# One decoder layer on eight cores: the second norm from early sums, a conv tap moved to ScalarE, a value block's low half in quarters and its block moved ahead of a conditioning product

## The chip, the cores and the metric

The kernel runs on all 8 cores of one Trainium2 chip, the same program on each with its own data. The time is device microseconds of the slowest core, from launch to end, and a kernel's time is the median over its runs. Engines: TensorE (PE, its weight loads PEld), VectorE (DVE), ScalarE (ACT), GpSimd (POOL), SyncE (SP, which only issues loads and stores here).

## What is computed

One step of a hybrid decoder layer for a prompt of 512 tokens and 8 decode tokens, in float32:

```python
mod = silu(c) @ w_ada + b_ada          # shift, scale, gate for both halves
h = rms_norm(x, g_pre_mix) * (1 + scale_m) + shift_m
u, q, k, v, z_pool, z_att = split(h @ w_in)
mix = (sigmoid(z_pool) * pool(u) + sigmoid(z_att) * attention(q, k, v)) @ w_out
x = x + gate_m * rms_norm(mix, g_post_mix)
h = rms_norm(x, g_pre_ffn) * (1 + scale_f) + shift_f
hc = b_conv + sum_j (conv_hist ++ h @ w_up)[j:j+T] * w_conv[j]     # width 3
a, b = split(hc)
x = x + gate_f * rms_norm((gelu(a) * b) @ w_down, g_post_ffn)
```

The attention has three head groups with dilations 1, 4 and 16; the outputs hold also the new keys, values and states.

## The kernel before, in words

Each core owns 64 prompt tokens, two halo tokens ahead of them and one decode token: 67 rows (`M`), 65 without the halo (`MO`). Keys and values of all 512 prompt tokens are computed on each core. Weights stream from HBM in blocks of one megabyte (128 x 2048 floats) into raw buffers. Most blocks are split into a high and a low half so that a float32 product becomes three faster ones: ScalarE copies the block rounded (`w_hi`, line 601), VectorE subtracts it (`w_lo`, line 815), TensorE multiplies high by high, low by high and high by low (`rows_times`, lines 1094 to 1102). The conditioning blocks (`ada`) and the decode token's value products (`dec_rows`, line 1127) use the raw block.

The order is written out by hand. `steps()` (line 79) lists all steps; every engine walks that list and issues its part of each step, in order. Splits run ahead of the list (`follower`, `AHEAD`: two blocks by default). `LOADS` is the list of loads in SyncE's order, with two blocks moved by hand (lines 159 to 163); each block takes the raw buffer that was used longest ago, and SyncE waits in order until the buffer's last reader is done: for a split block VectorE's low half, for a value block also the decode products (line 520).

Around the change:

- Start. `stats`, the products `ada` 0 and 2 with their folds, then step `h` 0: for eight pieces (four channel tiles by two column halves) ScalarE writes the high part of the modulated h and VectorE the low part (lines 903 to 915). VectorE makes the first block's low half inside this loop, behind the fourth piece (`if q == 4`). Then `ada` 1, two row blocks of V(1,0) (`v_blocks`, line 1103), folds 1 and 3 with `ada` 3, `h` 1, and in `rest` the decode products of V(1,0), which free the buffer for V(1,1).
- Norm. Each half of `out` is squared and summed on ScalarE (line 755). In step `norm` VectorE turns the sums into an inverse root r (`row_root`, line 828, with a square root on ScalarE, line 609, and four small operations), forms t = mix * r * gain and x + t per half (lines 1013, 1016), ScalarE squares the new x per half (line 766), a second inverse root follows, VectorE scales x (line 1021), TensorE transposes it in eight pieces (line 1341), VectorE modulates it (1032 to 1042) and makes its low part (1046), and `up` begins. The table load for the square root stands in step `out` 0 (line 759), and the split of the first `up` block comes in the step behind it.
- FFN. Eleven pairs of `up` blocks; two steps behind each pair TensorE transposes (`huT`), ScalarE applies the newest conv tap with the bias to 64 own tokens (line 785), and VectorE (`conv`) does the decode token's newest tap (1057), adds its history (1059) and the two older taps (1061, 1066). Then GELU on ScalarE, the product on GpSimd (589 to 593), eleven `down` blocks.
- End. Two squares, a root, and per half one operation for root and gain and one for the sum with x (lines 1074, 1076), then the stores (561, 562).

Of the kernel before, what the change touches and what calls it, by code (L numbers as in the profile page):

```python
# [5 lines left out]
F32 = mybir.dt.float32  # L6
# [6 lines left out]
P = 128  # L13
# [65 lines left out]
def steps():  # L79


    s = [("stats",), ("ada", 0), ("fold", 0), ("ada", 2), ("fold", 2), ("h", 0), ("ada", 1), ("V", 1, 0), ("fold", 1), ("ada", 3), ("fold", 3), ("h", 1)]
# [80 lines left out]
LOADS.insert(LOADS.index(("ada", NADA - 1)), ("own", "up", 0, 0))  # L163
# [124 lines left out]
def program(nc, ins, outs):  # L288
    with ExitStack() as ctx:
# [63 lines left out]
        nrm, ssum = new("nrm", [6]), new("ssum", [6])  # L353
# [39 lines left out]
        x_rows, t_rows, xn_rows = (late(n, [D]) for n in ("x_rows", "t_rows", "xn_rows"))  # L393

# [16 lines left out]
        mean_ready, rooted = sem("mean_ready"), sem("rooted")  # L411
        gates_done, modulated, hi_ready, lo_ready = (sem(x) for x in ("gates_done", "modulated", "hi_ready", "lo_ready"))
# [160 lines left out]
        def _(pool):  # L573
# [9 lines left out]
            mark(pool.tensor_tensor(hsc[:, :], hsc[:, :], hsc_t[:, :], ALU.add))  # L583
            mine()
            pool.tensor_tensor(hsc[:, :], hsc[:, :], vec[:, V_BC:V_BC + 2 * FT], ALU.add).then_inc(hsc_ready, 1)
# [10 lines left out]
        def _(act):  # L596
# [6 lines left out]
            def root(n, x, y):  # L603
                if n == 1:
                    for j in range(2):
                        freed(act, ("stats", j))
                else:
                    act.wait_ge(mean_ready, n - 1)
                act.activation(y, x, ACT.Sqrt).then_inc(rooted, 1)

            ahead = follower(split)
            for i, st in enumerate(STEPS):
# [137 lines left out]
                if kind == "own" and st[1] == "out" and st[3] == 1:  # L750
                    n = st[2]
                    b = full(act, st[:3])
                    if n:
                        act.wait_ge(summed, n)
                    act.activation(xn_rows[0:M, 0:512], b[0:M, :], ACT.Square, accum_out=ssum[0:M, n:n + 1]).then_inc(summed, 1)
                    if n == 0:
                        act.wait_ge(ones_set, 1)

                        act.activation(seed[:, 0:1], ones[:, 0:1], ACT.Sqrt)
                if kind == "norm":  # L760
                    root(2, nrm[0:M, 0:1], nrm[0:M, 1:2])
                    ahead(i)
                    for h in range(2):
                        act.wait_ge(updated, h + 1)
                        act.wait_ge(summed, 2 + h)
                        act.activation(xn_rows[0:M, 0:512], x_rows[0:M, 512 * h:512 * h + 512], ACT.Square,
                                       accum_out=ssum[0:M, 2 + h:3 + h]).then_inc(summed, 1)
# [719 lines left out]
```

## Time and profile before

| what | value |
|---|---|
| median of 2 runs | 450.76 us (450.58 to 450.93) |
| the profiled execution's own time | 449.92 us |
| its span, slowest core (core 2) | 447.5 us |
| spans of the cores | 440.1 to 447.5 us |
| TensorE, VectorE, ScalarE, GpSimd busy | 88%, 60%, 52%, 8% of the span |
| mean granted TensorE clock, core 2 | 0.957 |
| moved by DMA | 121.73 MB, mean 272 GB/s |

The busy share of TensorE is an average: a busy matmul engine is not one at its peak, and in several stages it waits. The span runs from the first to the last instruction of the slowest core; the time holds some 2.4 us more.

### The profile page before, as it was taken

Reading aid. Unit: us, or ns where it says so; the run is one execution under the profiler, and the core shown is the slowest. Engines: PE = TensorE matmul, PEld = TensorE weight load, DVE = VectorE, ACT = ScalarE, POOL = GpSimd, SP = SyncE. Lnnn points to the kernel's source line nnn. Section 1 sums busy time; section 2 is a strip of 40 time slices with the busy share of each in tenths; the row PEclk is TensorE's granted clock in tenths of the full one; section 3 lists DMA queues with packets and bytes.
Section 4 is the critical chain, followed back from the end, with each engine's and each line's share of the span. In section 5 each row is a group of like instructions: output and inputs, shape, how many; then the busy total and the mean of one; then the engine's idle time right before and its main releaser. Section 6 shows DMA issues by size and latency. Waiting matters only on the chain.

```text
span 447.5 us, 6136 instructions; the slowest of 8 cores (440.1 to 447.5 us)
## 1 busy us (share of the span) xinstructions
PE 394.7 (88%) x2360; PEld 265.1 (59%) x2360; DVE 268.8 (60%) x437; ACT 233.9 (52%) x288; POOL 36.1 (8%) x42
## 2 busy tenths in 40 slices
PE   1968989899999999999989989997849889999993
PEld 0625656587986887765755659763325555555551
DVE  1177463434324122234687784698568899999983
ACT  3444553635124213144747535773475898898751
POOL 0000000000000000000000000000000333433800
PEclk9955999999999999999999999998969999999998
DMA  8999299999998999994999988699999999999501
GB/s 212 334 343 322 99 248 248 307 302 278 298 284 259 304 298 299 270 317 156 289 250 277 305 246 320 207 316 321 347 313 338 343 332 316 320 324 316 198 2 24
DMA packets 17970, 121.73 MB, mean 272 GB/s; under 512 B 3035, under 2 KB 3419, under 8 KB 4723
## 3 DMA queue, kind: packets, MB, share of 16 engines
q1 hardware_dynamic: 17154, 119.75, 86.8%
q10 hardware_dynamic: 788, 1.60, 1.1%
q8 instruction: 19, 0.31, 0.3%
q14 instruction: 9, 0.07, 0.1%
HBM read 120.13 MB, written 12.28 MB: 296 GB/s over the span
## 4 chain that ended last, share of the span: by engine, by line
PE 51%; DVE 15%; DMA 12%; issue 10%; ACT 9%; SPq 2%; POOL 1%; DVEq 0%; ACTq 0%; POOLq 0%
PE bank L1196 10%; PE bank L1099 10%; PE bank L1100 9%; PE bank L1101 9%; DMA raw<-in_w_v 8%; DVE w_lo L815 7%; ACT w_hi L601 5%; DMA raw<-in_w_ada 5%; PE bank L1170 2%; PE bank L1295 2%; PE bank L1269 2%; PE bank L1184 1%; DVE cv L1061 1%; DVE S L948 1%; ACT cv L785 1%
## 5 line engine op out<-in xcount | busy, mean ns | idle before, releaser
L815 DVE TENSOR_TENSOR w_lo<-raw,w_hi 128x2048 fp32r<-128x2048 f32 x73 | 166.8, 2296 | 103.1 <-ACT w_hi L601 102.8
L601 ACT ACTIVATE w_hi<-raw 128x2048 fp32r<-128x2048 f32 x73 | 139.7, 1915 | 66.1 <-DMA raw<-in_w_k 17.9
L1099 PE MATMUL bank<-w_hi,h_hi 128*67 128x512 f32 (+1 forms) x168 | 70.6, 420 | 11.8 <-DVE w_lo L815 8.7
L1101 PE MATMUL bank<-w_hi,h_lo 128*67 128x512 f32 (+1 forms) x168 | 68.2, 406 | 0.0
L1100 PE MATMUL bank<-w_lo,h_hi 128*67 128x512 f32 (+1 forms) x168 | 68.0, 405 | 0.0
L589 POOL TENSOR_TENSOR gT_hi<-gm,cv 128x130 fp32r<-128x130 f32 x11 | 21.5, 1953 | 341.8 <-ACT gm L793 341.8
L1099 PEld LDWEIGHTS bank<-w_hi,h_hi 128*67 128x67 f32 (+1 forms) x168 | 27.7, 165 | 32.6 <-issue 22.9
L1101 PEld LDWEIGHTS bank<-w_hi,h_lo 128*67 128x67 f32 (+1 forms) x168 | 27.8, 165 | 12.8 <-issue 0.8
L1196 PE MATMUL bank<-h_hi,w_hi 128*128 128x258 f32 (+1 forms) x160 | 35.1, 284 | 0.0
L1196 PE MATMUL bank<-h_lo,w_hi 128*128 128x258 f32 (+1 forms) x160 | 34.8, 282 | 0.0
L1196 PE MATMUL bank<-h_hi,w_lo 128*128 128x258 f32 (+1 forms) x160 | 34.8, 282 | 0.0
L1100 PEld LDWEIGHTS bank<-w_lo,h_hi 128*67 128x67 f32 (+1 forms) x168 | 27.9, 166 | 11.3 <-issue 1.4
L1099 PE MATMUL bank<-w_hi,own_hi 128*67 128x512 f32 (+1 forms) x72 | 29.0, 403 | 1.0 <-DVE w_lo L815 1.0
L1100 PE MATMUL bank<-w_lo,own_hi 128*67 128x512 f32 (+1 forms) x72 | 28.3, 394 | 0.0
L1101 PE MATMUL bank<-w_hi,own_lo 128*67 128x512 f32 (+1 forms) x72 | 28.3, 393 | 0.0
L1196 PEld LDWEIGHTS bank<-h_hi,w_hi 128*128 128x128 f32 x160 | 25.7, 189 | 1.9 <-issue 1.7
L1196 PEld LDWEIGHTS bank<-h_hi,w_lo 128*128 128x128 f32 x160 | 25.8, 189 | 0.0
L1196 PEld LDWEIGHTS bank<-h_lo,w_hi 128*128 128x128 f32 x160 | 25.7, 189 | 0.0
L636 ACT ACTIVATE ada_rows<-bank 128x512 f32<-128x512 f32 x12 | 7.0, 593 | 31.5 <-PE bank L1159 16.9
L948 DVE CUSTOM_DVE_ANT_0 S<-bank,mask 67x512 f32<-67x512 f32 (+2 forms) x32 | 16.9, 569 | 6.8 <-PE bank L1269 6.4
L785 ACT ACTIVATE cv<-bank,vec 128x64 f32<-128x64 f32 x44 | 14.2, 404 | 11.5 <-PE bank L1348 11.5
L1099 PE MATMUL bank<-w_hi,gT_hi 128*65 128x512 f32 x44 | 17.5, 397 | 2.0 <-DVE w_lo L815 2.0
(191 smaller groups left out, 526.9 us busy)
## 6 DMA issues: line engine op xcount, KB each, us to landing
raw<-in_w_ada SPq DMA_DIRECT2D x24, 1024.0 KB, 17.0
raw<-in_w_up SPq DMA_DIRECT2D x22, 1024.0 KB, 10.0
raw<-in_w_down SPq DMA_DIRECT2D x11, 1024.0 KB, 7.2
raw<-in_w_z SPq DMA_DIRECT2D x8, 1024.0 KB, 20.4
out_cache<-in_cache SPq DMA_DIRECT2D x18, 414.0 KB, 15.7
raw<-in_w_v SPq DMA_DIRECT2D x6, 1024.0 KB, 14.5
raw<-in_w_q SPq DMA_DIRECT2D x6, 1024.0 KB, 16.2
raw<-in_w_k SPq DMA_DIRECT2D x6, 1024.0 KB, 19.8
```

Of the source, the lines that this page charges most:

```text
L589: mark(pool.tensor_tensor(gT_hi[:, at, :], g, c, ALU.mult))
L601: act.activation(w_hi[n % SLOTS][:, :], raw[BUF[s]][:, :], ACT.Copy).then_inc(hi_act, 1)
L785: ins_ = act.activation(cv[:, n % 3, j, 0:OWN], b[:, j, HALO:HALO + OWN], ACT.Identity, bias=vec[:, V_BC + t:V_BC + t + 1], scale=vec[:, V ...
L815: dve.tensor_tensor(w_lo[n % SLOTS][:, :], raw[BUF[s]][:, :], w_hi[n % SLOTS][:, :].bitcast(F32), ALU.subtract).then_inc(lo_dve, 1)
L948: dve.tensor_tensor_reduce(S[0:M, e, lo:hi], b[0:M, 0:hi - lo], mask[0:M, lo:hi], -1.0, BIG, ALU.add, ALU.min, smax[0:M, e, c:c + 1]).then ...
L1099: pe.matmul(out, hi[:, kt, cols], a, start=first and j == 0, stop=False)
L1100: pe.matmul(out, hi[:, kt, cols], b, start=False, stop=False)
L1101: ins_ = pe.matmul(out, lo[:, kt, cols], a, start=False, stop=last and j == len(kts) - 1)
L1170: ins_ = pe.matmul(b[32 * k:32 * k + 32, :], siluT[:, 4 * h + k, :], raw[BUF[s]][:, 512 * k:512 * k + 512], start=h == 0, stop=h == 1)
L1196: last.append(pe.matmul(o[:, 0:cs.stop - cs.start], w, x[:, k, cs], start=k == 0 and j == 0, stop=k == KT - 1 and j == 2))
L1269: last = [pe.matmul(o[0:M, at:at + w], qq[HD * e:HD * e + HD], kk[HD * e:HD * e + HD], start=True, stop=True) for e, o in enumerate(two)]
L1295: ins_ = pe.matmul(o[0:M, 0:HD], PT[0:w, t, :], v, start=t == 0, stop=t == len(KEYTILES) - 1)
```

## The change

- In the order, V(1,0) stands ahead of `ada` 1. The order of the loads there stays.
- The low half of that first block is made in four quarters by channel tile, each behind its piece of h, and TensorE waits for each tile's h and quarter by itself.
- The load of up(0,0) goes ahead of `ada` 10 instead of `ada` 11.
- The product of mix with the gain is formed per half without the root (t). The sum of squares of the updated x is put together as `r*r*sum(t*t) + 2*r*sum(x*t) + sum(x*x)`, from sums that are taken before the root r is known; x is updated later. TensorE multiplies x and t by two diagonal matrices in place of transposing a scaled x. The low part of the first four tiles of h moves ahead.
- ScalarE applies the newest tap to the decode token too; VectorE's operation for it and GpSimd's addition of the bias go.
- At the end, the product with the gain comes ahead of the root, one operation per half follows it, and the mean takes one operation.

```diff
-    s = [..., ("h", 0), ("ada", 1), ("V", 1, 0), ("fold", 1), ("ada", 3), ("fold", 3), ("h", 1)]
+    s = [..., ("h", 0), ("V", 1, 0), ("ada", 1), ("fold", 1), ("ada", 3), ("fold", 3), ("h", 1)]
...
-LOADS.insert(LOADS.index(("ada", NADA - 1)), ("own", "up", 0, 0))
+LOADS.insert(LOADS.index(("ada", LATE)), ("own", "up", 0, 0))
...
# ScalarE
+            def gained(n):
+                freed(act, ("own", "out", n))
+                act.wait_ge(summed, 1 if n == 0 else 4)
+                act.activation(xn_rows[0:M, 0:512], t_rows[0:M, 512 * n:512 * n + 512], ACT.Square, scale=D ** -0.5,
+                               accum_out=ssum[0:M, 2 + n:3 + n]).then_inc(summed, 1)
...
                     if n == 0:
+                        gained(n)
+                        act.wait_ge(xr_in, 16)
+                        act.wait_ge(summed, 2)
+                        act.activation(xn_rows[0:M, :], x_rows[0:M, :], ACT.Square, scale=D ** -0.5, accum_out=ssum[0:M, 4:5]).then_inc(summed, 1)
                         act.wait_ge(ones_set, 1)
                         act.activation(seed[:, 0:1], ones[:, 0:1], ACT.Sqrt)
                 if kind == "norm":
                     root(2, nrm[0:M, 0:1], nrm[0:M, 1:2])
+                    gained(1)
                     ahead(i)
-                    for h in range(2):
-                        act.wait_ge(updated, h + 1)
-                        act.wait_ge(summed, 2 + h)
-                        act.activation(xn_rows[0:M, 0:512], x_rows[0:M, 512 * h:512 * h + 512], ACT.Square, ...
...
-                        ins_ = act.activation(cv[:, n % 3, j, 0:OWN], b[:, j, HALO:HALO + OWN], ACT.Identity,
+                        ins_ = act.activation(cv[:, n % 3, j, 0:MO], b[:, j, HALO:HALO + MO], ACT.Identity,
...
# VectorE
+            def gain(n):
+                key, c = ("own", "out", n), slice(512 * n, 512 * n + 512)
+                dve.tensor_tensor(t_rows[0:M, c], bank[BANK[key][0]][0:M, :], gg[0][0:M, c], ALU.mult).then_inc(free(key), 1)
+            def times_x(n):
+                c = slice(512 * n, 512 * n + 512)
+                freed(dve, ("own", "out", n))
+                mark(dve.tensor_tensor_reduce(t2_rows[0:M, :], x_rows[0:M, c], t_rows[0:M, c], 2.0 / D, 0.0, ALU.mult, ALU.add, cross[0:M, n:n + 1]))
...
+                        if q < 4:
+                            dve.wait_ge(hi_act, 1)
+                            w = slice(512 * q, 512 * q + 512)
+                            dve.tensor_tensor(w_lo[0][:, w], raw[...][:, w], w_hi[0][:, w].bitcast(F32), ALU.subtract).then_inc(lo_first if q < 3 else lo_dve, 1)
...
+                if st == ("own", "out", 0, 1):
+                    full(dve, st[:3])
+                    dve.wait_ge(summed, 1)
+                    gain(0)
+                    dve.wait_ge(xr_in, 16)
+                    times_x(0)
+                    dve.wait_ge(summed, 3)
+                    mark(dve.tensor_scalar(cross[0:M, 3:4], ssum[0:M, 4:5], 1.0, EPS, ALU.mult, ALU.add))
                 if kind == "norm":
...
+                    row_root(2, 0, rows, 4)
+                    gain(1)
+                    times_x(1)
+                    row_inverse(2, rows, 5)
+                    mark(dve.tensor_tensor(cross[rows, 2:3], cross[rows, 0:1], cross[rows, 1:2], ALU.add))
+                    dve.wait_ge(summed, 5)
+                    mark(dve.tensor_tensor(nrm[rows, 2:3], ssum[rows, 2:3], ssum[rows, 3:4], ALU.add))
+                    mine()
+                    r = nrm[rows, 5:6]
+                    mark(dve.scalar_tensor_tensor(nrm[rows, 6:7], nrm[rows, 2:3], r, cross[rows, 2:3], ALU.mult, ALU.add))
+                    mine()
+                    mark(dve.scalar_tensor_tensor(nrm[rows, 7:8], nrm[rows, 6:7], r, cross[rows, 3:4], ALU.mult, ALU.add))
+                    mine()
+                    dve.tensor_scalar(nrm[rows, 0:1], nrm[rows, 7:8], EPS, None, ALU.max).then_inc(mean_ready, 1)
+                    row_inverse(3, rows, 8)
+                    mark(dve.tensor_tensor(nrm[rows, 9:10], r, nrm[rows, 8:9], ALU.mult))
+                    mark(dve.tensor_scalar(diag[rows, 0, :], ident[rows, 0:M], nrm[rows, 8:9], None, ALU.mult))
+                    mine()
+                    dve.tensor_scalar(diag[rows, 1, :], ident[rows, 0:M], nrm[rows, 9:10], None, ALU.mult).then_inc(xn_ready, 1)
...
+                        if j:
+                            h2_low(0)
...
+                    h2_low(1)
+                    dve.wait_ge(xn_ready, 1)
+                    for h in range(2):
+                        c = slice(512 * h, 512 * h + 512)
+                        dve.scalar_tensor_tensor(x_rows[0:M, c], t_rows[0:M, c], nrm[0:M, 5:6], x_rows[0:M, c], ALU.mult, ALU.add).then_inc(updated, 1)
...
-                    mark(dve.tensor_tensor(c[:, :, OWN:MO], b[:, :, M - 1:M], vec[:, t0 + 4 * FT:t0 + 4 * FT + 4].unsqueeze(2), ALU.mult))
-                    mine()
...
                 if kind == "end":
+                    dve.wait_ge(updated, 2)
+                    dve.wait_ge(summed, 6)
+                    mark(dve.tensor_tensor(t_rows[rows, 0:512], bank[BANK[("down", 0)][0]][rows, :], gg[1][rows, 0:512], ALU.mult))
+                    row_root(4, 6, rows, 7)
+                    mark(dve.tensor_tensor(t_rows[rows, 512:D], bank[BANK[("down", 1)][0]][rows, :], gg[1][rows, 512:D], ALU.mult))
+                    row_inverse(4, rows, 5)
                     for h in range(2):
                         c = slice(512 * h, 512 * h + 512)
+                        dve.scalar_tensor_tensor(t_rows[rows, c], t_rows[rows, c], nrm[rows, 5:6], x_rows[rows, c], ALU.mult, ALU.add).then_inc(y_ready, 1)
...
# TensorE
-            def rows_times(out, hi, lo, cols, kts, st, wc, first, last):
+            def rows_times(out, hi, lo, cols, kts, st, wc, first, last, by_tile=False):
...
+                    if by_tile:
+                        pe.wait_ge(lo_ready, j + 1)
+                        if j < 3:
+                            pe.wait_ge(lo_first, j + 1)
+                        else:
+                            pe.wait_ge(lo_dve, 1)
...
-                            ins_ = pe.transpose(o[:, M * t:M * t + M], xn_rows[0:M, c:c + P], ident[0:M, 0:M])
+                            pe.matmul(o[:, M * t:M * t + M], x_rows[0:M, c:c + P], diag[0:M, 0, :], start=True, stop=False)
+                            ins_ = pe.matmul(o[:, M * t:M * t + M], t_rows[0:M, c:c + P], diag[0:M, 1, :], start=False, stop=True)
```

## Rows read from the trace of the kernel before

**Rows 1.** The page: span, and the granted clock in 40 slices of 11.2 us.

```profile
span 447.5 us, 6136 instructions; the slowest of 8 cores (440.1 to 447.5 us)
...
PEclk9955999999999999999999999998969999999998
```

**Rows 2.** Waits of SyncE's queue, whole span: us in total, times, longest.

```profile
SPq L520 <- PE bank L1127: 19.5, 2, 18.7
```

**Rows 3.** Timeline, early stage: start us, us, engine, line, operation, tiles, count, idle before.

```profile
32.69 0.42 DVE L915 TENSOR_TENSOR h_lo<-xT,h_hi 128x256 fp32r<-128x256 f32 x1 [0.61 <-ACT xT L648]
...
35.45 2.28 DVE L815 TENSOR_TENSOR w_lo<-raw,w_hi 128x2048 fp32r<-128x2048 f32 x1
...
37.88 0.76 PE L1099 MATMUL bank<-w_hi,h_hi 128*128 128x512 f32 x1 [0.62 <-DVE w_lo L815]
...
46.27 0.95 PE L1184 MATMUL bank<-fold,ada_rows 128*128 128x2 f32 x8
...
47.15 1.92 PE L1159 MATMUL bank<-raw,siluT 128*32 128x512 f32 x16
...
49.79 1.05 PE L1184 MATMUL bank<-fold,ada_rows 128*128 128x2 f32 x8 [0.72 <-ACT ada_rows L636]
...
51.95 0.36 SPq L523 DMA_DIRECT2D raw<-in_w_v  x1
```

**Rows 4.** Waits of ScalarE, 52 to 200 us: us in total, times, longest.

```profile
ACT w_hi L601 <- DMA raw<-in_w_v: 17.7, 5, 9.6
```

**Rows 5.** Timeline, norm stage.

```profile
313.93 0.59 ACT L755 ACTIVATE xn_rows<-bank 67x512 f32<-67x512 f32 x1 [3.88 <-PE bank L1101]
...
316.03 1.90 ACT L601 ACTIVATE w_hi<-raw 128x2048 fp32r<-128x2048 f32 x1
...
317.96 2.29 DVE L815 TENSOR_TENSOR w_lo<-raw,w_hi 128x2048 fp32r<-128x2048 f32 x1 [5.59 <-ACT w_hi L601]
...
319.47 0.59 ACT L755 ACTIVATE xn_rows<-bank 67x512 f32<-67x512 f32 x1 [1.54 <-PE bank L1101]
...
327.34 1.13 PE L1341 MATMUL bank<-ident,xn_rows 67*128 67x67 f32 x8 [4.34 <-DVE xn_rows L1021]
...
331.52 0.66 PE L1099 MATMUL bank<-w_hi,h_hi 128*67 128x512 f32 x1 [3.06 <-issue]
```

**Rows 6.** Windows, FFN: us; busy of PE, PEld, DVE, ACT, POOL; clock, DMA share, GB/s.

```profile
383.50:390.00 6.50, 5.93 (x30) 3.42 (x29) 6.39 (x13) 5.58 (x8) 2.63 (x4) 1.00 0.98 324
```

**Rows 7.** Timeline, end.

```profile
440.58 0.16 DVE L831 TENSOR_TENSOR nrm<-ssum 65x1 f32<-65x1 f32 x1 [4.77 <-ACT xn_rows L803]
...
442.74 0.69 DVE L1076 TENSOR_TENSOR t_rows<-t_rows,x_rows 65x512 f32<-65x512 f32 x1
...
444.84 0.48 SPq L561 DMA_DIRECT2D out_y<-t_rows  x1
```

**Rows 8.** Chain that ended last, in order of time: start us, us, what.

```profile
43.34 0.43 PE bank L1099
...
44.11 0.23 PE bank L1101
...
46.20 0.23 PE bank L1101
...
338.08 0.23 PE bank L1099
```

**Rows 9.** Timeline of VectorE, one conv step.

```profile
389.41 0.16 DVE L1057 TENSOR_TENSOR cv<-bank,vec 128x4 f32<-128x4 f32 x1
389.60 0.19 DVE L1059 TENSOR_TENSOR cv<-cv,hsc 128x4 f32<-128x4 f32 x1
```

**Rows 10.** Groups by form, TensorE, 270 to 285 us: busy us, mean ns, idle before.

```profile
L1325 PE MATMUL bank<-pooledT,raw 128*128 128x67 f32 x32 | 3.7, 275 | 0.0
```

**Rows 11.** Windows, 331 to 337 us (columns as in rows 6).

```profile
331.00:337.00 6.00, 5.47 (x13) 3.06 (x14) 4.48 (x5) 4.05 (x4) 0.00 (x0) 0.50 1.01 315
```

**Rows 12.** Timeline, longest weight loads of TensorE, early stage.

```profile
10.52 0.76 PEld L1146 LDWEIGHTS bank<-sq,ones 128*128 128x128 f32 x2
```

More of the change, by code:

```diff
@@ L79, in steps @@
 def steps():
-    s = [("stats",), ("ada", 0), ("fold", 0), ("ada", 2), ("fold", 2), ("h", 0), ("ada", 1), ("V", 1, 0), ("fold", 1), ("ada", 3), ("fold", 3), ("h", 1)]
+    s = [("stats",), ("ada", 0), ("fold", 0), ("ada", 2), ("fold", 2), ("h", 0), ("V", 1, 0), ("ada", 1), ("fold", 1), ("ada", 3), ("fold", 3), ("h", 1)]
     late, folds = [("adl", n, h) for n in range(EARLY, LATE) for h in range(2)], []
@@ L352, in program @@
         smax, nmax, den, rden = new("smax", [2, 4]), new("nmax", [2]), new("den", [2]), new("rden", [2])
-        nrm, ssum = new("nrm", [6]), new("ssum", [6])
+        nrm, ssum, cross = new("nrm", [10]), new("ssum", [8]), new("cross", [4])
         def over(first, end):
@@ L582, in _ @@
             mine()
-            mark(pool.tensor_tensor(hsc[:, :], hsc[:, :], hsc_t[:, :], ALU.add))
-            mine()
-            pool.tensor_tensor(hsc[:, :], hsc[:, :], vec[:, V_BC:V_BC + 2 * FT], ALU.add).then_inc(hsc_ready, 1)
+            pool.tensor_tensor(hsc[:, :], hsc[:, :], hsc_t[:, :], ALU.add).then_inc(hsc_ready, 1)
             for n in range(UPC):
@@ L1007, in _ @@
                     dve.scalar_tensor_tensor(mT_lo[:, c, MO:], b[:, :, 0:HALO], 0.5, mT_hi[:, c, MO:].bitcast(F32), ALU.mult, ALU.subtract).then_inc(free(st), 1)
-                if kind == "norm":
-                    dve.wait_ge(xr_in, 16)
-                    row_root(2, 0, slice(0, M), 2)
-                    for h in range(2):
-                        c, key = slice(512 * h, 512 * h + 512), ("own", "out", h)
-                        dve.scalar_tensor_tensor(t_rows[0:M, c], bank[BANK[key][0]][0:M, :], nrm[0:M, 5:6], gg[0][0:M, c],
-                                                 ALU.mult, ALU.mult).then_inc(free(key), 1)
-                        freed(dve, key)
-                        dve.tensor_tensor(x_rows[0:M, c], x_rows[0:M, c], t_rows[0:M, c], ALU.add).then_inc(updated, 1)
-                    dve.wait_ge(updated, 2)
-                    row_root(3, 2, slice(0, M), 4)
-                    for h in range(2):
-                        c = slice(512 * h, 512 * h + 512)
-                        dve.tensor_scalar(xn_rows[0:M, c], x_rows[0:M, c], nrm[0:M, 5:6], None, ALU.mult).then_inc(xn_ready, 1)
+                if st == ("own", "out", 0, 1):
[6 more added lines that the diff above has]
+                    mark(dve.tensor_scalar(cross[0:M, 3:4], ssum[0:M, 4:5], 1.0, EPS, ALU.mult, ALU.add))
@@ new lines, in _ @@
+                if kind == "norm":
+                    rows = slice(0, M)
+                    row_root(2, 0, rows, 4)
[17 more added lines that the diff above has]
+                    dve.tensor_scalar(diag[rows, 1, :], ident[rows, 0:M], nrm[rows, 9:10], None, ALU.mult).then_inc(xn_ready, 1)
@@ L1110, in v_blocks @@
                     cols, key = blocks[b], ("V", g, b)
-                    if g == 1 and b in (2, 0):
+                    by_tile = (g, half, b) == (1, 0, 2)
+                    if g == 1 and b in (2, 0) and not by_tile:
                         pe.wait_ge(lo_ready, 8 * half + (4 if b == 2 else 8))
@@ L1114, in v_blocks @@
                     m = cols.stop - cols.start
-                    ins_ = rows_times(o[0:m, :], h_hi, h_lo, cols, range(4 * half, 4 * half + 4), ("V", g, half), (0, 512, 512), half == 0, half == 1)
+                    ins_ = rows_times(o[0:m, :], h_hi, h_lo, cols, range(4 * half, 4 * half + 4), ("V", g, half), (0, 512, 512), half == 0, half == 1, by_tile)
                     if half:
```

40 lines of the change are left out of this document (19 added, 21 removed).

## The prediction

> **What bounds the kernel now.** I read the page first, then windows, waits, the chain and the timelines of the slowest core, core 2. Its span is 447.5 us [rows 1], its execution's own time 449.92 us, so 2.42 us lie around the span; the median of the runs shown is 450.76 us, 0.84 us above that execution. The sum below is made against 449.92, and 0.84 is added at the end.
>
> No single engine bounds it; the change touches four places, each with a limit of its own.
> - Early, the load queue. SyncE waits 18.7 us for the decode products of line 1127 [rows 2], and the second half of value block 1 goes out only at 51.95 us [rows 3]. After that loads are used as they land: from 52 to 200 us ScalarE's high halves wait 17.7 us for value weights alone [rows 4]. When the decode products end sets when this stream starts.
> - The norm, a chain through ScalarE, VectorE and TensorE: from the square that follows the last `out` matmul (319.47) to the first `up` matmul at 331.52 [rows 5] nothing large runs beside it.
> - The FFN, VectorE: 6.39 of 6.50 us busy in a window [rows 6], TensorE 5.93, ScalarE 5.58.
> - The end, a serial chain after the last matmul [rows 7].
>
> **Early stage.** Today the low half of V(1,0)'s weights is one 2.28 us subtraction behind four pieces of h (35.45 to 37.73), and TensorE starts the block at 37.88, after the products of `ada` 1 [rows 3]. The change makes it four quarters, one behind each piece, and puts the block ahead of `ada` 1. The first piece's low half ends at 32.69 + 0.42 = 33.11. A quarter of 512 columns is not in the trace: 2.28/4 = 0.57 from below, 0.69 for 512 columns on fewer rows from above [rows 7]; I take 0.60, nearer the same instruction. TensorE starts at 33.75, 4.13 us earlier. Four quarters add at most 0.2 us to VectorE's queue; the next tile is due every 3 x 0.43 = 1.28 us and VectorE delivers the fourth by 37.9, when 33.75 + 3.8 = 37.6 is asked for: the new tile waits cost TensorE 0.3 at most, with every later matmul queued behind them.
>
> The granted clock decides how long 24 matmuls last: 0.43 us apart until between 43.8 and 44.1, then 0.23 [rows 8]; I take 43.9. So it rose 6.0 us after the block's start. All 24 at 0.23 would end at 39.4; with the rise left at 43.9 the block ends at 44.15. I take the rise to move with the start: end at 46.43 - 4.13 = 42.30. What was hidden is now exposed: `ada` 1, 1.92 us at the faster level as `ada` 3 shows, and the copy behind it, 49.07 to 49.79 = 0.72 [rows 3]. Fold 1 starts at 42.30 + 2.64 = 44.94 instead of 46.27, and about 0.1 is lost because it no longer overlaps the block's tail. Everything from there to the load at 51.95 keeps its length. Gain 1.2 us; by the bounds of the block's end, from a loss of 0.6 to a gain of 4.1. Since loads are then used as they land, I carry it whole to the end; if the stream absorbs it, 0.
>
> **Norm.** The second mean square now comes from three sums (t squared, x times t, x squared), and t is formed per half as soon as that half's matmuls end. But this puts work ahead of other work. On ScalarE, after the first half's square (313.93), come a wait for VectorE's product (0.69 by [rows 7], and 0.05), the square of t (0.59 and 0.10 until the accumulator is read) and the square of 1024 columns of x. The last is bounded by 0.59 for half its width and 1.90 for twice its width [rows 5]; I take 1.13, a straight line between them with the accumulator. With handovers that is 2.7 us, and behind it stand the table load and the high half of up(0,0) (316.03); VectorE's low half of it (317.96, 2.29 us) and then the root's first step follow in order. Today that low half ends at 320.25, just as the second half's square arrives (319.47 + 0.69 = 320.16), so nothing covers the delay: the root starts at 322.95.
>
> From there to the first product on TensorE today: 320.25 to 327.34 = 7.09 us. New, with 0.19 us for each small dependent step [rows 9]: product and sum of the second half, 2 x 0.69 and 0.1, the root beside them: 1.5. Four steps of the inverse root, 0.8. Four steps for the second mean square, 0.8. The root on ScalarE and back, 0.25. Four steps, 0.8. The product and two diagonals of 67 columns, 0.6 with the handover. Sum 4.75: TensorE starts at 327.7, 0.35 later. Squares and t are cheaper only after the delay has been paid.
>
> Eight transpositions of 1.13 us in all become sixteen products. Their nearest row is the pool map's: 32 in 3.7 us, 0.115 each, with the clock near 1.00 [rows 10, 1]. At the 0.50 granted here [rows 11] I double it: 0.23, or 3.7 for sixteen, and 0.2 to the first reader. Bounds: 0.115, and 0.61 if each product waited out a weight load of 0.38, the longest here [rows 12]. I stay with 0.23: the map changes weights at each product too. The Trainium skill, "TensorE: Matmul & The Clock Gate", section "Terms", says that the transpose mode is four times faster for FP32; an estimate by that, 0.56 for a product where a transposition takes 0.14, would make sixteen cost 9.0 us and the whole 452.7. The rows stand at 0.23 to 0.14, a factor of 1.6, and do not bear it out.
>
> The second half is ready at 331.6. The low half of the first four tiles now comes right behind three products of the second half: 0.43 + 0.32 + 0.43 by the low half's row, less overlap, so up(0,0) starts at 332.6 instead of 331.52: 1.1 later. Up(0,0) runs at the 0.50 level to 337 [rows 11], and the next block's matmuls at 338.08 are 0.23 apart [rows 8]. If the rise stays, 1.1 us at 0.43 a matmul is made up at 0.23 and costs 0.6; if it moves along, 1.1. I take 0.8 lost. Bounds: products at 0.115 and x's square at 0.69 would give a gain of 1.2, products at 0.61 a loss of 7.
>
> The update of x moves behind the low halves: two operations of 0.69, with the low halves of up(0,1) and up(1,0) queued behind them. VectorE is then about 2 us late, but TensorE needs up(0,1) only after 12 matmuls and a fold. I cost it at nothing; uncovered it would be 1.4.
>
> **Load order.** Up(0,0) is fetched ahead of `ada` 10. At nothing: its high half starts at 316.03 directly behind ScalarE's own work, no load waited for, and `ada` 10 is used only after `out`. Without that cover it is one megabyte at 315 GB/s [rows 11], 3.3 us. Up(2,0) now waits for the low half of up(0,0) to free its buffer; it stands four weight blocks behind it in the order.
>
> **FFN.** Eleven conv steps each lose one VectorE operation with its wait: the next starts 0.19 after it [rows 9]. ScalarE writes 65 instead of 64 columns: nothing. VectorE is the bound and shortens by 11 x 0.19 = 2.1 us; TensorE with 5.93 of 6.50 comes next, still below 6.50 - 0.19 = 6.31. Bounds 0 and 2.1. GpSimd's dropped addition lies early, beside everything.
>
> **End.** The first half's product with the gain goes beside the last matmuls, the mean needs one small step instead of two (0.19), the second half's product (0.69) lies partly beside ScalarE's root. From 440.58: step 0.1, product 0.7, four inverse steps 0.8, then one operation per half instead of two: 442.2, 442.9, 443.6. Today the second half leaves at 444.84 [rows 7], now near 443.98, because the first half's two issues must be through. Gain 0.9; bounds 0.5 and 1.2.
>
> **Sum.** -1.2 + 0.8 - 2.1 - 0.9 = -3.4; 449.92 - 3.4 + 0.84 = 447.4 us, 0.7% less.
>
> **Rivals.**
> 1. The early gain is lost, 448.6: the clock rises no earlier, or the load stream swallows it. For it: exposed `ada` 1 and its copy take 2.6 of 4.1. Against: loads used at landing. Chance 0.13.
> 2. The sixteen products bring the clock back before up(0,0). They fill 3.7 us where the trace has 1.13 of work and 3 us idle, so the 12 matmuls cost 0.23 instead of 0.43: 2.4 less on 1.1 lost, a gain of 1.3 instead of the 0.8 lost: 445.3. Against: today's V block worked 6 us before the rise. Chance 0.14.
> 3. The FFN does not shorten, because ScalarE or TensorE turns out to set its pace: 449.5. Their 5.58 and 5.93 of 6.50 speak against it. Chance 0.06.
> 4. Slower: the weight loads of the products, rows of x and t, stand in series with them, 0.61 each, so up(0,0) is 16 x 0.38 = 6.1 later: 453.5. It decides from 0.23 + 3.4/16 = 0.44 a product. For it: x and t are new weights sixteen times, on an idle engine. Against: the map's 0.115 with as many loads. Chance 0.06. (The skill's rule named above would land on this side as well.)
>
> **Numbers.** My forecast has 0.57, with its own range 445.9 to 448.9; 0.04 is left for anything else. The range 444.7 to 449.7 holds the first three and the forecast, and leaves out most of the fourth. 2% of 450.76 is 9 us, about what a measurement of this kernel can tell from no change; only several bounds together reach it. Faster by more 0.03, within 0.95, slower by more 0.02.
>
> **What would show it.** The load of V(1,1) issued near 50.8 us; V(1,0) starting near 33.8; a gap of 0.7 before fold 1. The high half of up(0,0) starting 4.8 us after the first `out` square instead of 2.1; TensorE's products 3.7 us long; up(0,0) about 13.1 us after the second `out` square starts instead of 12.05. Conv steps 0.19 us closer to each other. The end from last square to last issue 0.9 shorter. I am wrong if the norm stage gets shorter, if the conv steps keep their distance, or if the early start does not move the load.

## The result, and the profile after

The changed kernel takes 467.38 us (median of 11 executions, 466.44 to 486.52), the kernel before 450.45 us (10 executions, 449.46 to 450.96) on the same chip: a ratio of 1.039, 95% interval 1.037 to 1.041, 16.9 us slower. I had forecast 447.4. Ratios leave out executions in which one die is slower than the other; here the granted clock is itself the effect, so below pairs of cores (0 and 1, 2 and 3, 4 and 5, 6 and 7) are counted over all executions.

The page of the profiled execution (its own time 467.97 us, slowest core 5), span and granted clock in 40 slices of 11.6 us, against [rows 1]:

```profile
span 465.9 us, 6189 instructions; the slowest of 8 cores (444.1 to 465.9 us)
...
PEclk9958988888888888888999999998876999999998
```

From the sixth slice to the nineteenth stands an 8 where the kernel before has a 9. The spans of the cores show whose:

```profile
core 0: 451.3 us, clock 0.958
core 1: 444.6 us, clock 0.961
core 2: 465.4 us, clock 0.894
core 3: 463.9 us, clock 0.900
core 4: 461.5 us, clock 0.900
core 5: 465.9 us, clock 0.891
core 6: 446.7 us, clock 0.965
core 7: 444.1 us, clock 0.961
```

Two pairs, 2 and 3, 4 and 5, are slow; of the other four cores three end where cores of the kernel before end (440.1 to 447.5), core 0 at 451.3. Windows of core 4 and core 7 (us; busy of PE, PEld, DVE, ACT, POOL; clock, DMA share, GB/s):

```profile
core 4: us, PE busy (x) PEld busy (x) DVE busy (x) ACT busy (x) POOL busy (x), PEclk, DMA share, GB/s
40.00:56.00 16.00, 14.52 (x90) 8.93 (x89) 9.43 (x23) 8.85 (x16) 0.80 (x3) 1.00 0.74 242
58.00:90.00 32.00, 31.19 (x123) 20.76 (x122) 14.89 (x8) 14.58 (x14) 0.00 (x0) 0.81 0.96 267
90.00:218.00 128.00, 126.99 (x787) 101.81 (x786) 36.03 (x32) 34.16 (x39) 0.00 (x0) 0.81 0.81 249
222.00:300.00 78.00, 73.65 (x640) 52.34 (x637) 54.63 (x126) 46.40 (x54) 0.00 (x0) 1.00 0.93 273
...
core 7: us, PE busy (x) PEld busy (x) DVE busy (x) ACT busy (x) POOL busy (x), PEclk, DMA share, GB/s
...
90.00:218.00 128.00, 125.82 (x882) 98.10 (x881) 45.62 (x56) 45.72 (x50) 0.00 (x0) 1.00 0.95 284
```

From 58 to 218 us core 4 runs at 0.81, a level between 1.2 and 2.4 GHz that the profile of the kernel before shows on no core; from 90 to 218 us it gets 787 matmuls done where core 7 does 882. In each of the 12 executions for which clocks were kept at least two pairs were at a mean clock of 0.89 to 0.90 or below, 32 of 48 pairs in all, now these, now others. The Trainium skill, "TensorE: Matmul & The Clock Gate", section "Seeing it yourself", tells of a peak-current limiter that sets a whole die to 13/16 of the clock once three of its cores run dense matmuls. The level agrees; the extent does not: pairs fall here, not dies. Nor need dense matmuls on all eight cores bring it: core 4 of the kernel before is at 1.00 from 56 to 220 us, with TensorE busy for 160 of the 164 us.

The steps of the prediction are read on core 7, which kept its clock. Early stage, against [rows 3] (timeline: start us, us, engine, line, operation, tiles, count, idle before):

```profile
32.68 0.68 DVE L941 TENSOR_TENSOR w_lo<-raw,w_hi 128x512 fp32r<-128x512 f32 x1
...
33.51 0.76 PE L1151 MATMUL bank<-w_hi,h_hi 128*128 128x512 f32 x1 [3.29 <-DVE w_lo L941]
...
37.15 0.39 PE L1153 MATMUL bank<-w_hi,h_lo 128*128 128x512 f32 x1
...
40.93 1.92 PE L1212 MATMUL bank<-raw,siluT 128*32 128x512 f32 x16
...
43.62 1.02 PE L1237 MATMUL bank<-fold,ada_rows 128*128 128x2 f32 x8 [0.76 <-issue]
...
47.22 1.05 PE L1237 MATMUL bank<-fold,ada_rows 128*128 128x2 f32 x8 [0.72 <-ACT ada_rows L642]
...
49.37 0.36 SPq L525 DMA_DIRECT2D raw<-in_w_v  x1
```

V(1,0) starts at 33.51; its matmuls are 0.43 us apart at first and 0.23 from 37.15 on. Behind it come `ada` 1, a pause of 0.76 us, fold 1, `ada` 3 and the pause of 0.72 us that the kernel before has too. Norm, against [rows 5]:

```profile
308.17 0.59 ACT L761 ACTIVATE xn_rows<-bank 67x512 f32<-67x512 f32 x1 [3.72 <-PE bank L1153]
...
313.07 1.89 ACT L601 ACTIVATE w_hi<-raw 128x2048 fp32r<-128x2048 f32 x1
...
317.20 0.15 DVE L839 SCALAR_TENSOR_TENSOR nrm<-ssum 67x1 f32<-67x1 f32 x1
...
322.06 0.67 PE L1394 MATMUL bank<-diag,x_rows 67*128 67x67 f32 x2 [4.79 <-DVE diag L1062]
322.52 0.63 PE L1395 MATMUL bank<-diag,t_rows 67*128 67x67 f32 x2
...
328.50 0.63 PE L1395 MATMUL bank<-diag,t_rows 67*128 67x67 f32 x2
...
330.18 0.66 PE L1151 MATMUL bank<-w_hi,h_hi 128*67 128x512 f32 x1 [1.05 <-issue]
```

Sixteen products, each marked x2 (two matmul instructions), 0.43 us from one to the next, take 6.9 us; from the first `out` square to up(0,0) it takes 22.0 us where [rows 5] have 17.59. Those 4.4 us are 2.7 for a later root, 2.2 gained between root and first product (4.86 for 7.09), 5.7 for products in place of transpositions (6.87 for 1.13), and 1.8 gained behind them. FFN, against [rows 9]:

```profile
382.48 4.57 DVE L823 TENSOR_TENSOR w_lo<-raw,w_hi 128x2048 fp32r<-128x2048 f32 x2
...
385.46 1.85 POOL L589 TENSOR_TENSOR gT_hi<-gm,cv 128x130 fp32r<-128x130 f32 x1 [3.73 <-ACT gm L799]
386.96 0.38 DVE L1101 TENSOR_TENSOR cv<-cv,hsc 128x4 f32<-128x4 f32 x1
387.26 0.85 DVE L1103 SCALAR_TENSOR_TENSOR cv<-bank,vec,cv 128x64 f32<-128x64 f32 x4
387.28 0.41 POOL L590 TENSOR_TENSOR gm<-gm,cv 128x130 f32<-128x130 f32 x1
```

The same GpSimd operation in the kernel before, in the conv step of [rows 9]:

```profile
387.91 1.85 POOL L589 TENSOR_TENSOR gT_hi<-gm,cv 128x130 fp32r<-128x130 f32 x1 [3.72 <-ACT gm L793]
```

The decode add, 0.19 us in [rows 9], now takes 0.38 and ends with GpSimd's operation, at 387.3. That one lasts 1.85 us where its like on line 590 lasts 0.41: it ends 0.26 us behind VectorE's low halves (387.05; 0.27 in the kernel before), so it stands until they are through. The period of a conv step is 6.56 us before and after, on all cores. End, against [rows 7]:

```profile
437.40 0.59 ACT L809 ACTIVATE xn_rows<-bank 65x512 f32<-65x512 f32 x1 [0.70 <-PE bank L1153]
...
438.11 0.16 DVE L839 SCALAR_TENSOR_TENSOR nrm<-ssum 65x1 f32<-65x1 f32 x1 [0.25 <-ACT xn_rows L809]
...
439.55 1.41 DVE L1122 SCALAR_TENSOR_TENSOR t_rows<-t_rows,nrm,x_rows 65x512 f32<-65x512 f32 x2
...
441.43 0.48 SPq L563 DMA_DIRECT2D out_y<-t_rows  x1
```

From the root's first step to this issue are 3.32 us; [rows 7] have 4.26. Mean over the cores, last matmul to end: 8.09 us before, 7.11 after.

### The profile page after: what moved, and what is told of

It is laid out like the page before. It is cut to its first block, busy times and chain, and to the rows that moved or that the text cites. A ratio compares the mean times of both kernels' runs of the same rounds, so it can differ in the third digit from the quotient of the medians.

```text
span 465.9 us, 6189 instructions; the slowest of 8 cores (444.1 to 465.9 us)
## 1 busy us (share of the span) xinstructions
PE 418.5 (90%) x2384; PEld 285.6 (61%) x2384; DVE 270.2 (58%) x436; ACT 235.4 (51%) x290; POOL 35.6 (8%) x41
## 4 chain that ended last, share of the span: by engine, by line
PE 62%; DVE 13%; issue 8%; ACT 8%; DMA 6%; SPq 1%; POOL 1%; DVEq 0%; ACTq 0%; POOLq 0%
PE bank L1249 14%; PE bank L1151 11%; PE bank L1152 11%; PE bank L1153 11%; DVE w_lo L823 6%; DMA raw<-in_w_ada 5%; ACT w_hi L601 4%; PE bank L1223 3%; PE bank L1237 2%; PE bank L1322 2%; DMA raw<-in_w_v 1%; PE bank L1348 1%; PE bank L1212 1%; DVE cv L1103 1%; DVE S L974 1%
## 5 line engine op out<-in xcount | busy, mean ns | idle before, releaser
L823 DVE TENSOR_TENSOR w_lo<-raw,w_hi 128x2048 fp32r<-128x2048 f32 x72 | 164.5, 2296 | 90.1 <-ACT w_hi L601 89.7
L1151 PE MATMUL bank<-w_hi,h_hi 128*67 128x512 f32 (+1 forms) x168 | 72.9, 434 | 10.8 <-DVE w_lo L823 6.4
L589 POOL TENSOR_TENSOR gT_hi<-gm,cv 128x130 fp32r<-128x130 f32 x11 | 21.3, 1933 | 361.1 <-ACT gm L799 361.1
L1249 PE MATMUL bank<-h_hi,w_hi 128*128 128x258 f32 (+1 forms) x160 | 38.1, 307 | 0.0
L1249 PE MATMUL bank<-h_lo,w_hi 128*128 128x258 f32 (+1 forms) x160 | 37.7, 304 | 0.0
L1249 PE MATMUL bank<-h_hi,w_lo 128*128 128x258 f32 (+1 forms) x160 | 37.7, 304 | 0.0
L1249 PEld LDWEIGHTS bank<-h_hi,w_hi 128*128 128x128 f32 x160 | 29.6, 219 | 2.3 <-issue 2.1
L1249 PEld LDWEIGHTS bank<-h_lo,w_hi 128*128 128x128 f32 x160 | 29.5, 219 | 0.0
L1249 PEld LDWEIGHTS bank<-h_hi,w_lo 128*128 128x128 f32 x160 | 29.5, 219 | 0.0
L974 DVE CUSTOM_DVE_ANT_0 S<-bank,mask 67x512 f32<-67x512 f32 (+2 forms) x32 | 16.9, 569 | 7.9 <-PE bank L1322 7.5
L663 ACT ACTIVATE kT<-bank 128x258 f32<-128x258 f32 x12 | 4.6, 384 | 30.6 <-PE bank L1249 30.6
L791 ACT ACTIVATE cv<-bank,vec 128x65 f32<-128x65 f32 x44 | 14.3, 406 | 11.4 <-PE bank L1402 11.4
```

The source lines that it names most:

```text
L589: mark(pool.tensor_tensor(gT_hi[:, at, :], g, c, ALU.mult))
L791: ins_ = act.activation(cv[:, n % 3, j, 0:MO], b[:, j, HALO:HALO + MO], ACT.Identity, bias=vec[:, V_BC + t:V_BC + t + 1], scale=vec[:, V_W ...
L823: dve.tensor_tensor(w_lo[n % SLOTS][:, :], raw[BUF[s]][:, :], w_hi[n % SLOTS][:, :].bitcast(F32), ALU.subtract).then_inc(lo_dve, 1)
L974: dve.tensor_tensor_reduce(S[0:M, e, lo:hi], b[0:M, 0:hi - lo], mask[0:M, lo:hi], -1.0, BIG, ALU.add, ALU.min, smax[0:M, e, c:c + 1]).then ...
L1151: pe.matmul(out, hi[:, kt, cols], a, start=first and j == 0, stop=False)
L1249: last.append(pe.matmul(o[:, 0:cs.stop - cs.start], w, x[:, k, cs], start=k == 0 and j == 0, stop=k == KT - 1 and j == 2))
```

## The experiments

The clock falls at 56 to 57 us, so only the early part stands ahead of it. First, which part of the change brings it, then what in it does. Counted as fallen are pairs of cores with both mean clocks below 0.905.

**The early part alone, and the change without it.** The first is the kernel before with the early edits, the second the changed kernel with order, quarters and waits by tile undone.

> The kernel before with the early part alone (V(1,0) ahead of ada 1, low half in quarters by channel tile). Theory A: this part alone brings the granted clock of 0.8125 that the changed kernel shows on pairs of cores from about 57 to 220 us. Then one to three pairs of cores show 0.8125 over that stretch and a mean clock near 0.89 to 0.90, and the time is 450.5 plus 12 to 17 = 462 to 468 us; the cores at full clock keep the norm's 12.05 us and the FFN's period of 6.56 us. Theory B (something else of the change, such as the longer norm, draws the clock down): no core at 0.8125 and a time within 1 us of 450.5, or 449.3 with the gain of 1.2 that I forecast.

> The changed kernel without its early part (order and low half as before; norm, load order, conv and end changed). Theory A: no core at 0.8125; the time is 450.5 plus 4.4 for the norm, 0 for the FFN, minus 0.95 for the end = 453.9 us (452.5 to 454.5). Theory B: pairs at 0.8125 as in the changed kernel, 465 to 468 us.

Measured: 464.21 us for the early part alone, 17 of 36 pairs; 451.73 us without it, 0 of 16; before on that chip 448.81, 0 of 52 (ratio of the second 1.007, 1.005 to 1.010: 2.9 us over before, where I had expected 3.4). Theory A holds. The norm takes 21.95 us in the second, 17.61 before (means of the cores).

**Order alone, quarters alone.**

```diff
 order:    ("h", 0), ("V", 1, 0), ("ada", 1), ("fold", 1), ...    # low half whole
 quarters: ("h", 0), ("ada", 1), ("V", 1, 0), ("fold", 1), ...    # low half by tile
```

> The kernel before with V(1,0) ahead of ada 1 alone; the low half stays one operation behind four pieces of h. If what counts is that the block's matmuls run at the full clock several us earlier, beside the pieces of h, this does not do it: the block starts at 37.9 as before, no core at 0.8125; ada 1 and its copy come behind the block, so the load of V(1,1) leaves 1 to 2.5 us later and the time is 450.5 to 453 us. If the new order of the steps alone is enough, pairs of cores at 0.8125 and 462 to 468 us.

> The kernel before with the low half in quarters and TensorE's waits by tile alone; ada 1 stays ahead of V(1,0). TensorE ends ada 1 at 37.3 in the kernel before, so the block starts 0.6 us earlier at most. If an early block at full clock is what counts: no core at 0.8125, 449.9 to 450.7 us. If the quarters on VectorE or the finer waits are enough by themselves: pairs of cores at 0.8125, 462 to 468 us.

Measured: order alone 468.83 us, 15 of 24 pairs, though the block starts at 37.5, as in the kernel before (38.0); my favoured reading (an earlier block at full clock) falls. Quarters alone 447.48 us, ratio 0.997 (0.995 to 0.999), 2 of 40 pairs. So the order brings the clock down, and the quarters carry the early gain: from the start of `ada` 2's fold, which stands ahead of the change, to V(1,1)'s load it takes 21.3 us (mean of the cores) against 22.3 before, 21.4 with both (21.5 in the changed kernel), 25.5 with the order alone.

**What in the order.** Three tries at once: `ada` 3 computed twice, nine products of the block repeated, and the idle time ahead of the block filled.

```diff
+ for turn in range(2 if st == ("ada", 3) else 1):                                   # ada 3 twice
+ rows_times(take(("fold", 1)), h_hi, h_lo, ..., range(0, 3), ...)                   # nine products more
+ pe.matmul(o[...], siluT[:, k, :], w_hi[0][...].bitcast(F32), ...)   # x16, ahead of the block
```

> The kernel before, with the sixteen products of ada 3 made twice into the same bank (the second pass starts the sums again, so nothing else changes). The order stays: V(1,0) behind ada 1, 0.3 to 0.6 us idle on TensorE ahead of it. Theory A1 (two ada products, 1.92 us each, at full clock between the first V(1,0) and V(1,1) are what draws the clock down): pairs of cores at 0.8125 from about 57 us, 462 to 469 us. Theory A2 (the idle TensorE ahead of V(1,0), 3.3 us in the changed kernel and 7.3 us with the order alone, is what does it): no core at 0.8125, and the time is that of before plus at most 1.9 us. Theory A3 (any 1.9 us more of dense work at full clock there does it): pairs at 0.8125, as A1.

> The kernel before, with nine more of V(1,0)'s own matmuls (three channel tiles by three products, into the bank of fold 1, which overwrites them) behind the block: 9 x 0.23 = 2.1 us more of dense work at full clock, of the ordinary kind. Theory A1 (ada products) and A2 (idle ahead of the block): no core at 0.8125, time of before plus at most 2.1 us. Theory A3 (any more dense work there): pairs of cores at 0.8125, 462 to 469 us.

> The kernel with V(1,0) ahead of ada 1 alone, as in the order experiment, but with TensorE's idle time ahead of the block filled: sixteen products of the ada form (siluT by the block's high half, into the block's bank, which the block then starts anew), eight behind the first piece's low part of h and eight behind the fourth. Theory A2 (the idle time ahead of the block): no core at 0.8125, about 2 to 4 us above before, since ada 1 still stands behind the block. Theory A1 and A3 (what follows the block at full clock): pairs of cores at 0.8125 as with the order alone, 465 to 470 us.

Measured: 451.26 us (5 of 40 pairs), 460.56 (2 of 16; a median between executions of 450.1 and 454.6 and of 466.6 and 470.6), 466.79 (13 of 20); before on this chip 450.24, itself with 4 of 52. The idle time ahead of the block is out as the cause. Added work moves the share little: from 8% to 12.5%, in samples that small not told from nothing.

**Pauses.** What is left is that the order gives TensorE a second pause at full clock.

```diff
+ v_blocks(1, 0, (2, 3)).then_inc(gap_in, 1); pe.wait_ge(gap_out, 3)      # kernel before, a pause added
- ("ada", 1), ("fold", 1), ("ada", 3), ("fold", 3)
+ ("ada", 1), ("ada", 3), ("fold", 1), ("fold", 3)                        # order alone, one pause
```

> The kernel before, with a pause of TensorE behind the block V(1,0): it signals ScalarE, which makes three dependent copies of 128 elements (about 0.2 us each) and signals back, so TensorE stands 0.6 to 0.9 us at full clock before fold 1. The order alone has two such pauses between V(1,0) and V(1,1), the kernel before one. Theory A4 (each pause and restart at full clock on all eight cores is what draws the clock down): more than half of the pairs of cores at 0.8125 as with the order alone, 462 to 469 us. Theory A6 (what ada 1 itself does behind the block at full clock): as seldom as before on the same chip, time of before plus at most 0.9 us.

> V(1,0) ahead of ada 1 alone as in the order experiment, but ada 3 directly behind ada 1 and both folds behind them, so that between V(1,0) and V(1,1) TensorE pauses about once (0.7 us, for the copy of ada 3) in place of twice. Theory A4 (pauses): as seldom at 0.8125 as the kernel before on the same chip, 450 to 453 us. Theory A6 (two different ada products behind the block at full clock): more than half of the pairs at 0.8125, 464 to 469 us.

Measured: with the pause added 464.11 us, 7 of 44 pairs, in 6 of 11 executions (the other five 450.1 to 450.6), against 0 of 116 pairs for the kernel before beside it; with one pause taken out of the order 451.13 us, 3 of 40. Both go the way of the pauses, the first less far than I asked. The added pause, core 7:

```profile
47.36 1.05 PE L1191 MATMUL bank<-fold,ada_rows 128*128 128x2 f32 x8 [0.76 <-ACT seed L658]
...
50.99 1.05 PE L1191 MATMUL bank<-fold,ada_rows 128*128 128x2 f32 x8 [0.72 <-ACT ada_rows L637]
```

The test that decides fills the pauses, adding work, and leaves the order as it is:

```diff
                     give(ins_, st)                                        # ada 1 and ada 3
+                    rows_times(take(("fold", st[1])), ..., range(0, 1), ("V", 1, 0), ...)   # 3 products
```

> V(1,0) ahead of ada 1 alone, with the two pauses of 0.7 us behind ada 1 and ada 3 filled by three of V(1,0)'s own products each (0.23 us a product, into the bank of the fold, which overwrites them). Theory A4 (pauses of TensorE at full clock between V(1,0) and V(1,1)): 0.8125 on at most a tenth of the pairs of cores, 450 to 453 us. Theory A6 (ada 1 and ada 3 behind the block at full clock, whatever stands between): more than half of the pairs, 464 to 470 us.

> The changed kernel in full, with the same six filling products in its two pauses. Theory A4: 0.8125 on at most a tenth of the pairs; the time is that of the changed kernel without the clock, 1.0 to 1.5 us under the kernel without its early part, so 2 us above before (451 to 453 us). Theory A6: more than half of the pairs, 465 to 469 us.

> The kernel before with two added pauses of 0.76 us, behind V(1,0) and behind fold 1, so three in all with the one ahead of fold 3. Theory A4: 0.8125 on more pairs than with one added pause (8 of 44), a third or more; 464 to 469 us in most runs. Theory A6: as seldom as the kernel before on the same chip, before plus at most 1.7 us.

> The order alone once more, on the chip of the other three, as their control: more than half of the pairs at 0.8125, 465 to 470 us. If it is seldom at 0.8125 on this chip, the other three say little.

(By the count used here, the 8 of 44 in these expectations is 7.) Measured, on one chip with the kernel before at 449.14 us and 0 of 52 pairs: the order alone 468.56 us, 15 of 16 pairs; with its pauses filled 451.61 us, 0 of 16; the changed kernel with its pauses filled 450.61 us, 1 of 40, ratio 1.0035 (1.002 to 1.005); two pauses added to the kernel before 467.97 us, 9 of 24. Core 7 of the order alone, then with the pauses filled:

```profile
46.00 1.93 PE L1159 MATMUL bank<-raw,siluT 128*32 128x512 f32 x16
48.69 1.02 PE L1184 MATMUL bank<-fold,ada_rows 128*128 128x2 f32 x8 [0.76 <-issue]
...
52.29 1.05 PE L1184 MATMUL bank<-fold,ada_rows 128*128 128x2 f32 x8 [0.72 <-ACT ada_rows L636]
```

```profile
44.99 1.92 PE L1159 MATMUL bank<-raw,siluT 128*32 128x512 f32 x16
47.68 1.02 PE L1186 MATMUL bank<-fold,ada_rows 128*128 128x2 f32 x8
...
51.30 1.03 PE L1186 MATMUL bank<-fold,ada_rows 128*128 128x2 f32 x8
```

The folds stand at the same distances, without idle ahead of them: 1.5 us of idle time filled with six products, and 17 us are gone (468.56 to 451.61). Theory A4 holds, A6 falls. The kernel with two pauses added is no clean copy of the order's: in its profiled execution, which has no pair at 0.81, every core drops to 1.2 GHz behind the second pause (core 7 at 0.50 from 48 to 58 us), and core 7 of the order alone does not. Still open: why the order's two pauses do more (15 of 16) than two in the kernel before with one added (7 of 44), and why pairs of cores fall together.

**Norm.** One kernel moves the squares behind the high half and keeps the products; one also brings back transpositions and moves the decode add. Both stand on the change without its early part.

```diff
-                    if n == 0:  gained(n); ... x_rows squared        # ScalarE, behind the first square
+                    if n:       gained(0); ... x_rows squared        # ahead of the second, behind the split
-  pe.matmul(o, x_rows, diag[0:M, 0, :], ...); pe.matmul(o, t_rows, diag[0:M, 1, :], ...)
+  pe.transpose(o, xn_rows, ident)              # x updated beside the second root, then scaled per half
```

> The changed kernel without its early part, with the squares of t (first half) and of x moved behind ScalarE's high half of up(0,0); the sixteen float32 products stay. By my account (delay 1.2 us, products 6.9 us) the time from the first out square to up(0,0) falls from 21.5 to 20.1 to 20.5 us and stays 3 us above the 17.2 of before; the sixteen products still take 6.9 us. If the delayed high half was most of the loss, it falls to 17 to 18 us. Time: 1.0 to 1.4 us under the kernel without the early part.

> The changed kernel without its early part, and with two repairs. Norm: the squares of t (first half) and of x stand behind ScalarE's high half of up(0,0), and the sixteen float32 products are eight transpositions again (x is updated while ScalarE takes the second root, then scaled per half). By my account of the loss (products 0.43 us each, 6.9 us; delay of the high half 1.2 us) the time from the first out square to up(0,0) falls from 21.5 us to 15.3 to 16.0, under the 17.2 of before. If instead the longer chain of small VectorE operations were the cost, it stays above 17.2. FFN: the decode add stands behind the newest-but-one taps, so that it no longer runs into GpSimd's operation. If that wait of VectorE for GpSimd sets the period and the taps from PSUM can pass beside GpSimd, the period of a pair falls from 6.56 to 6.2 to 6.4 us; if the taps, which also read and write SBUF, wait just the same, it stays at 6.56. Time: 451.7 minus 5.9 minus 0 to 3.5 = 442.3 to 445.8 us.

The first: 447.77 us (before 449.27), norm 18.4 us on the mean, 17.4 to 19.1, against 21.95 with the squares ahead. The expectations count this stretch some 0.4 us shorter (17.2 before, where I have 17.6 here), so 18.0 by their count: far under my account of 20.1 to 20.5, at the edge of the other. Core 7:

```profile
309.81 0.59 ACT L765 ACTIVATE xn_rows<-bank 67x512 f32<-67x512 f32 x1 [3.80 <-PE bank L1140]
...
316.48 0.16 DVE L837 SCALAR_TENSOR_TENSOR nrm<-ssum 67x1 f32<-67x1 f32 x1 [0.34 <-ACT xn_rows L765]
...
321.40 0.41 PE L1380 MATMUL bank<-diag,x_rows 67*128 67x67 f32 x2 [2.47 <-DVE diag L1055]
321.65 0.39 PE L1381 MATMUL bank<-diag,t_rows 67*128 67x67 f32 x2
321.87 0.39 PE L1380 MATMUL bank<-diag,x_rows 67*128 67x67 f32 x2
...
322.82 0.64 PE L1381 MATMUL bank<-diag,t_rows 67*128 67x67 f32 x2
323.25 0.63 PE L1380 MATMUL bank<-diag,x_rows 67*128 67x67 f32 x2
```

The root starts 6.67 us after the first square, 9.03 in the changed kernel: the delay was 2.4 us, not the 1.2 by which the second square moved. And the first products, 0.22 apart, still meet the full clock; at half clock they are 0.43 apart. So the sixteen take 5.6 us on the mean in place of 6.9, and 2.4 and 1.2 make up the 3.6 gained. The second kernel: 444.69 us (before 450.24; ratio 0.987, 0.981 to 0.993), norm 15.6 us, 2.8 less again without the products. The two runs do not rank the losses by themselves, as moving the squares also makes the products faster; by the rows of the changed kernel the products cost 5.7 us over transpositions, the delay 2.4 to 2.7. Its FFN, core 7:

```profile
366.90 1.85 POOL L588 TENSOR_TENSOR gT_hi<-gm,cv 128x130 fp32r<-128x130 f32 x1 [3.79 <-ACT gm L799]
368.39 0.85 DVE L1094 SCALAR_TENSOR_TENSOR cv<-bank,vec,cv 128x64 f32<-128x64 f32 x4
...
369.16 0.16 DVE L1095 TENSOR_TENSOR cv<-cv,hsc 128x4 f32<-128x4 f32 x1
```

The taps, one operand from PSUM, run beside GpSimd's operation to 368.75; the add behind them takes 0.16, and the period falls to 6.44 us on all cores. The wait of the add for GpSimd is shown; the 6.2 to 6.4 that I gave was a little too much.

**The parts that pay, together:** quarters with the old order, the mended norm, the add behind the taps, the end.

> The changed kernel with V(1,0) behind ada 1 again (quarters by channel tile kept), the repaired norm (squares behind the high half, transpositions) and the decode add behind the taps. If the parts add up: 1.3 us from the quarters, 1.5 to 2 from the norm, 11 x 0.12 = 1.3 from the FFN and 0.95 from the end make 5.0 to 5.6 us under before, a ratio of 0.988 to 0.989 or a little less; pairs of cores at 0.8125 no more often than before on the same chip. If the early gain is swallowed by the load stream: 3.7 to 4.2 us under before.

442.09 us against 449.27, ratio 0.984 (0.982 to 0.987): 7.2 us faster, under 2% but clear of the noise. By stage, means of the cores against the profile of before: the stretch to the scores 2.1, from there to the norm 0.8, norm 1.9, up(0,0) to the first conv 0.7, ten conv periods 1.2, end 1.0. One of six executions had two pairs at a low clock.

## Why the prediction was wrong, step by step

- **Early: the step that failed first.** I named the exposed pause ("a gap of 0.7 before fold 1", the copy of 0.72) and priced it at its own length. The start (33.51 for 33.75) and the gap (0.76) came as said. What the pause does to the granted clock was in no term, no rival and no bound: 17 us, by the order with and without its pauses. Nor did the profile of the kernel before show it, with one pause and no pair at 0.81. The other miss is small: I let the rise to the full clock move with the block, 6.0 us behind its start, as on core 2. On core 7 it came 3.6 us behind it (2.6 in the kernel before), so fold 1 starts at 43.62 for 44.94, but the kernel before had reached it sooner too (44.54 on core 7, 46.27 on core 2). The gain at the load is 0.9 for the 1.2 forecast (22.3 to 21.4 us from `ada` 2's fold), and the quarters alone give 1.0.
- **Norm: the term mis-sized is the product.** The delay (root 2.7 us later) and the chain (4.75 forecast, 317.20 to 322.06 = 4.86) held. The sixteen products were put at 0.23 each, 3.7 us; they take 0.43, 6.9. I read x32 in [rows 10] as 32 products. They are 16 of two instructions each, so 0.23 at full clock; doubled at 0.50 that gives 0.46, which the price from the row should have been. Up(0,0) starts 4.4 us later, where I had 1.1 and, with 0.3 made up behind it, 0.8. The factor of 1.6 by which I set the dearer estimate of 0.56 a product aside was the same misreading: 0.43 to 0.14 for a transposition is 3.0. My slower rival priced a product at 0.61, its weight load in series; 0.43 lies just under the 0.44 from which it was to decide. Whether weight loads take a part of the 0.43, no run shows.
- **FFN: the step that failed is "VectorE is the bound and shortens by 11 x 0.19".** The removed operation had run in the shadow of VectorE's wait for GpSimd, as its operand came from PSUM; the add, both operands in SBUF, waits to the same end without it. Gain 0, the outcome of rival 3 by a mechanism I did not name. In the kernel before the add waited next to nothing (0.19, and 0.16 without a wait), so its row gave no sign; GpSimd's row did, 1.85 us against 0.41 for its like. The Trainium skill, "SBUF — State Buffer", section "SBUF: two separate sides", has it that a VectorE operation with two SBUF inputs and a GpSimd operation that reads SBUF exclude each other for their whole length. Both traces agree: 0.38 us for the add beside GpSimd, 0.16 behind it.
- **End: right**, 0.9 forecast, 0.98 measured on the mean. **Load order: right at nothing**; the high half of up(0,0) starts at 313.07 without a wait for its load.
- **Rival 2** fell: up(0,0) starts at half clock (0.50 from 329 to 334 us on core 7), the products ahead of it notwithstanding.
- **Sum.** Without the fall of the clock, its two pauses filled, the change costs 1.5 us (450.61 to 449.14) where I had -3.4. Of the 4.9 between, the norm is 3.5, the FFN 2.1 and the early stage 0.3; of the 1.0 the other way, 0.3 lies between up(0,0) and the first conv step (18.4 to 18.1 on the mean), the rest was not followed. The other 17 are the clock.

## What to carry to other kernels

Between dense blocks on all eight cores, a pause of under a microsecond can cost far more than its length, as here 17 us for two of 0.7: look at the granted clock of every core after each reordering, and fill such a pause with work or move a step into it. A price that hangs on when the clock rises is read on several cores, not on the slowest alone. Before a row's count becomes a price, check how many instructions one operation makes, and at which clock the row ran. Taking an operation out pays only if the next one does not wait for something else until the same time; here the operation on PSUM had run while GpSimd's lasted, and was free.

## What was not expected of the hardware

- A granted clock of 0.81 on pairs of cores, from 56 to 61 us until 218 to 223 us in the profiled executions, brought by two TensorE pauses of 0.7 us at full clock and gone when they are filled (15 of 16 pairs against 0 of 16). The kernel before had it on 0 of 116, 0 of 52 and 0 of 52 pairs on three chips and on 4 of 52 on another. In each of the five profiles that show it (the changed kernel, the early part, the order twice, the order with the time ahead filled) a fallen pair is back at full clock 160 to 163 us after its fall, both of its cores after the same time: what the kernels differ in is how many pairs fall, not for how long.
- Core 4 at 0.81 did 787 matmuls where core 7 did 882, 11% fewer rather than 19%; that fits a stretch in part bound by its loads, which no run tests.
- A float32 product of 67 columns: two instructions, 0.22 us at full clock, 0.43 at half; eight transpositions of the same size 0.83 to 1.13 us in all.
